# A decoder block on eight cores: the first 512 KB of x is issued by ScalarE instead of SyncE

## The diff under test

The transfer of `xa[:, 0:1]` leaves SyncE's list and stands in ScalarE's, between the column biases and the first activation. Its semaphore and its readers stay as they were, and so does the transfer of the rest of x.

```diff
-X_AFTER = (("A", 0), ("A", 3))
+X_AFTER = ("A", 3)
@@ SyncE
-                if (kind, b) in X_AFTER:
-                    i = X_AFTER.index((kind, b))
-                    c = (slice(0, 1), slice(1, KCH))[i]
-                    sp.dma_start(xa[:, c, :, :], xa_in[:, c, :, :]).then_inc(s_x[i], 16)
+                if (kind, b) == X_AFTER:
+                    sp.dma_start(xa[:, 1:KCH, :, :], xa_in[:, 1:KCH, :, :]).then_inc(s_x[1], 16)
@@ ScalarE
             a.dma_start(mod[0:1, 0:2, :], b_ada[0:2, :].unsqueeze(0)).then_inc(s_bias, 16)
+            a.dma_start(xa[:, 0:1, :, :], xa_in[:, 0:1, :, :]).then_inc(s_x[0], 16)
             act.wait_ge(s_csm, 1)
```

## What the kernel has to compute

```python
def reference(x, c, w_ada, b_ada, ...):
    h = x
    mod = jax.nn.silu(c) @ w_ada[l] + b_ada[l]
    shift1, scale1, gate1, shift2, scale2, gate2 = jnp.split(mod[:, None, :], N_MOD, axis=-1)
    xn = rmsnorm(h, g_pre1[l]) * (1.0 + scale1) + shift1
    proj = xn @ w_in[l]
    x_pool, q_lat, kv_lat, k_rope, gate_a, gate_b = jnp.split(proj, split_at, axis=-1)
    y_pool = multiscale_pool(x_pool, w_pool_group[l], pool_scale[l]) @ w_pool_o[l]
    y_mla = latent_attention(q_lat, kv_lat, k_rope, ...) @ w_mla_o[l]
    merged = jax.nn.sigmoid(gate_a) * y_pool + jax.nn.sigmoid(gate_b) * y_mla
    h = h + gate1 * rmsnorm(merged @ w_out[l], g_post1[l])
    xn2 = rmsnorm(h, g_pre2[l]) * (1.0 + scale2) + shift2
    y2 = peer(xn2, w_query[l], sub_keys1[l], sub_keys2[l], expert_u[l], expert_v[l])
    return h + gate2 * rmsnorm(y2, g_post2[l])
```

## The kernel as it stood

| what | value |
|---|---|
| time, median of 3 runs | 396.88 us (395.72 to 401.62) |
| the profiled execution: its time | 395.39 us |
| its span, slowest core | 393.0 us (cores 390.2 to 393.0) |
| PE busy | 246.5 us (63%) |
| DVE busy | 217.3 us (55%) |
| ACT busy | 105.9 us (27%) |
| moved by DMA | 126.76 MB, mean 323 GB/s |

### One profiled run, no edit

One profiled execution on the slowest core, in us unless ns is written; L12 is line 12 of the kernel. 1 busy time (PEld: TensorE's weight loads), 2 busy tenths in 40 slices (PEclk: granted clock), 3 DMA queues, 4 the chain that ended last, 5 costly groups with the idle time before them and its releaser, 6 DMA issues.

```text
span 393.0 us, 3081 instructions; the slowest of 8 cores (390.2 to 393.0 us)
## 1 busy us (share of the span) xinstructions
PE 246.5 (63%) x969; PEld 95.9 (24%) x969; DVE 217.3 (55%) x438; ACT 105.9 (27%) x292; POOL 86.0 (22%) x92
## 2 busy tenths in 40 slices
PE   0528689999752973984427566574662555666963
PEld 0528585435210222442002001010100110000110
DVE  2779728878483213170398666973349733343352
ACT  1342203122300022232207222072220622222324
POOL 4024020000000000025114443136321253322500
PEclk9956688899985897799555855657555585555698
DMA  7999999999999999999999999999999999999991
GB/s 196 316 333 319 302 358 318 339 335 343 341 339 339 336 342 333 343 329 341 334 340 337 330 330 343 324 346 328 338 337 337 333 333 329 325 334 334 332 301 57
DMA packets 18133, 126.76 MB, mean 323 GB/s; under 512 B 2035, under 2 KB 2307, under 8 KB 3523
## 3 DMA queue, kind: packets, MB, share of 16 engines
q0 software_dynamic: 9648, 67.11, 50.7%
q1 hardware_dynamic: 8290, 59.30, 45.3%
q10 hardware_dynamic: 180, 0.16, 0.1%
HBM read 126.31 MB, written 0.26 MB: 322 GB/s over the span
## 4 chain that ended last, share of the span: by engine, by line
DMA 52%; PE 23%; DVE 13%; ACT 5%; issue 3%; POOL 2%; SPq 2%; POOLq 0%; DVEq 0%
DMA raw<-in_expert_uv,eidx 29%; PE bank L874 20%; DMA ring<-in_wstream 18%; DMA raw<-in_expert_uv,last_idx 5%; DVE mod L603 3%; DVE raw L851 2%; PE bank L924 2%; SPq L341 1%; POOL raw L407 1%; ACT wd L561 1%; POOL raw L417 1%; ACT L553 1%; ACT L539 1%; ACT wg L557 1%; DVE cand L819 1%
## 5 line engine op out<-in xcount | busy, mean ns | idle before, releaser
L874 PE MATMUL bank<-raw,wd 128*64 128x512 f32 x256 | 107.7, 953 | 87.1 <-ACT wd L561 84.3
L851 DVE SCALAR_TENSOR_TENSOR raw<-raw,xn2d 128x1024 f32<-128x1024 f32 x64 | 77.9, 1224 | 93.0 <-DMA raw<-in_expert_uv,eidx 89.8
L407 POOL DMA_INDIRECT raw<-in_expert_uv,eidx x61 | 65.4, 1072 | 236.9 <-DVE eidx L826 118.7
L603 DVE SCALAR_TENSOR_TENSOR mod<-ring,csm,mod 128x512 f32<-128x512 f32 (+1 forms) x64 | 66.0, 1031 | 10.8 <-DMA ring<-in_wstream 5.3
L874 PEld LDWEIGHTS bank<-raw,wd 128*64 128x64 f32 x256 | 19.2, 191 | 173.5 <-ACT wd L561 160.3
L553 ACT ACTIVATE gel<-actv 128x1 f32<-128x1 f32 x64 | 12.9, 201 | 136.3 <-DVE raw L851 136.3
L874 PE MATMUL bank<-ring,xw 128*64 128x512 f32 (+1 forms) x80 | 26.2, 695 | 1.2 <-DMA ring<-in_wstream 1.2
L561 ACT ACTIVATE wd<-keep,wg 128x64 f32<-128x64 f32 x64 | 22.2, 347 | 2.1
L557 ACT ACTIVATE wg<-gate,gel 128x1 f32<-128x1 f32 x64 | 18.8, 294 | 2.1
L874 PE MATMUL bank<-ring,xn2T 128*64 128x256 f32 x128 | 17.2, 430 | 0.7 <-ACT xn2T L521 0.7
L924 PE MATMUL bank<-latw,xa 128*128 128x160 f32 x64 | 13.4, 377 | 5.8 <-ACT xa L450 5.8
(11 more groups left out here) (192 smaller groups left out, 264.6 us busy)
## 6 DMA issues: line engine op xcount, KB each, us to landing
ring<-in_wstream SPq DMA_DIRECT2D x50, 1024.0 KB, 18.9
latw<-in_lat_w SPq DMA_DIRECT2D x2, 832.0 KB, 26.5
tab<-in_tab SPq DMA_DIRECT2D x1, 1571.5 KB, 37.2
xa<-in_xa SPq DMA_DIRECT2D x1, 1536.0 KB, 21.1
key_sb<-in_keys SPq DMA_DIRECT2D x1, 1024.0 KB, 24.9
raw<-in_expert_uv,eidx POOLq DMA_INDIRECT x61, 20.5
xa<-in_xa SPq DMA_DIRECT2D x1, 512.0 KB, 10.2
wkT<-in_k_upT SPq DMA_DIRECT2D x1, 256.0 KB, 34.5
```

Source lines behind the costliest of these rows:

```text
L407: nc.gpsimd.indirect_dma_start(raw[:, n % NB].rearrange("p a d -> p (a d)"), None, expert_uv, index).then_inc(s_got[n % NB], 16)
L603: last = v.scalar_tensor_tensor(m, rows_in, csm[:, 2, k:k + 1], m, ALU.mult, ALU.add)
L851: v.scalar_tensor_tensor(raw[:, n % NB, 0, :], raw[:, n % NB, 0, :], 1.0, xn2d[:].rearrange("p e n -> p (e n)"), ALU.mult, ALU.mult, accum ...
L874: return nc.tensor.matmul(o, l, r, start=bool(first), stop=bool(last))
```

## Forecast, written ahead of the run

The prediction took the kernel to be bound by its transfers at the start, and summed 396.9 - 0.3 = 396.6 us, with 8 times in 10 between 394.6 and 398.6 us.

## Measured

The edit cost 0.58% of the run time.

The kernel became slower, by little but clearly: 398.45 us median of 22 runs (397.1 to 400.2) beside 396.46 us for the kernel before, also of 22 runs, the first three among them. The ratio is 1.0058, with a 95% interval of 1.0046 to 1.007, which is 2.3 us of 396.5. A ratio compares, here and in the experiments, only executions in which neither die of the chip ran longer than the other at a lower granted clock.

The account below looks back on a forecast made before the run.

Parts of the forecast that it names:

- No byte is saved, and block 1 comes sooner: Start of kernel: same bytes moved; stream block 1, which VectorE waits for 2.48 us, lands 1 to 2 us sooner.
- x lands at 10 to 13 us, within the room of TensorE's idle time: Slice of x, sharing engines from 5 us, lands at 10 to 13; TensorE's 2.44 us idle before the column sums covers that.
- the whole 32.29 us wait is for bytes in order, so a gain dies at its end, 40.8 us: VectorE's transfer wait, 8.53 to 40.82 us: the 512 KB is still ahead of its end, so the gain is about 0.
- SyncE's earlier issues fill 0.2 to 0.5 us of the first 10: First 10 us, DMA engines 74% busy: SyncE issuing earlier may fill 0.2 to 0.5 us.
- The slower case: ScalarE's queue served badly: x at about 20 us, sums slip some 6 us, ring blocks late, 401 us; over 2% slower: 0.03.

## Looking back

### Why the prediction was wrong

**The main cause.** The first 512 KB of x, which hold the window (the core's own 80 columns), arrived later: at 16.1 us instead of 10.8 in the median of the cores. VectorE, which takes its instructions in order, stood 6.4 us before the one that needed it, on core 0. What followed was late by 4 to 6 us: the second half of the modulation's scales by 4.8 us in the core median, and SyncE's next block, which waits until TensorE frees the ring place of weight block 0, by 5.7 (68.2 us instead of 62.4). The transfers, which bound this kernel (a share of about 0.99 from 60 to 300 us before), fell from a share of 0.998 to 0.897 in 70 to 80 us. 0.67 MB less was moved in 60 to 90 us, or 2.0 us at 338 GB/s, of 2.3 us lost, and it was not made up by 300 us.

Two runs show the cause. With VectorE taking modulation block 2 ahead of that instruction, and x as late as ever, the ratio to the kernel before was 1.0008, where the changed kernel had 1.0085 on a chip of nearly the same speed; in the kernel before, with x early, the same exchange was worth 0.16%. With x put late on SyncE's own queue, behind block 2, and nothing of it on ScalarE's, the ratio was 1.0093.

**No byte is saved, and block 1 comes sooner: right, and worth nothing.** VectorE's 2.48 us wait for block 1 was gone, and 18.5 MB were moved in the first 60 us in both kernels. The second queue cost no rate.

**That x lands at 10 to 13 us, within the room of TensorE's idle time: the step that failed.** x landed at 15.5 to 17.4 us. No row had given the 10 to 13 us. With x issued at 1.3 us but on ScalarE's queue it landed at 14.0 us, against 10.8 from SyncE's queue (9.9 on a chip of that run's speed). So 3 to 4 us come from the place among the transfers and about 2 from the later issue. In SyncE's list only 1 MB was ahead of x; in its own queue x shared the engines with blocks of SyncE's. While its packets moved, from 8.2 to 15.4 us in the core median of the changed kernel's trace, 1.7 MB of SyncE's queue moved beside its 0.5 MB. The Trainium skill, page "DMA: Bandwidth & Descriptors", section "Queues, rings and completion order", states that each DMA engine goes round its queues packet by packet, so a transfer alone in its queue shares instead of passing the others; the 1.7 MB beside 0.5 MB agree with that.

The room was 2.44 us, and 5.04 us of delay (core 0) went over it. The mean of the window's squares came at 21.85 instead of 18.39 us, as TensorE's sums ahead of it also took 3.54 us instead of 2.80. Then modulation block 3, at 26.78 us, took 5.70 us instead of 3.10, while GpSimd's additions (25.95 to 31.15 us) ran beside it; before, they began at 26.74, when block 3 was over. It is so on all eight cores, where block 3 took 4.8 to 6.0 us instead of 3.1. By the first shift column (L617, L618 before) core 0 was 6.07 us late. That the additions stretch VectorE's work is only read from this overlap; no run took them away. By the Trainium skill, page "SBUF — State Buffer", section "SBUF: two separate sides", a VectorE operation with two SBUF inputs and a GpSimd operation that reads SBUF exclude each other; the 5.70 us beside 3.10 agree.

**That the whole 32.29 us wait is for bytes in order, so a gain dies at its end, 40.8 us: half of it.** A gain dies there, a loss doesn't. The chain names what ended last, and VectorE was only 0.54 us ahead of that landing (the kernel before waits 0.54 us for the block at 40.91 us). So 4.02 of the 6.07 us came through to the second half of the scales, at 48.08 instead of 44.06 us; 0.54 us were covered by that wait, and 1.4 us by the window's normalisation, which took 1.09 us instead of 2.50.

**That SyncE's earlier issues fill 0.2 to 0.5 us of the first 10: not seen.** Core 0 had a DMA share of 0.81 instead of 0.74 in its first 10 us, but the mean of the eight cores was 0.768 in both.

**The slower case had the mechanism and not the chance.** It named late x, late ring blocks and 401 us, with x at 20 us and 6 us of delay. Measured were 16.1 us, 4 to 6 us and 398.45 us. It was held for unlikely because x was put at 10 to 13 us.

**Why 4 to 6 us of delay cost 2.3.** SyncE runs ahead by 8 ring places, and in the kernel before the issued transfers outlast its wait for weight block 0. The first part of a delay is covered by what is still in flight. In the changed kernel the core on which that wait ended at 66.1 us still had a DMA share of 0.99 in 70 to 80 us; from 67.4 to 69.2 us the share fell from 0.96 to 0.78, which is 1.8 us of transfers for 1.8 us of delay. With TensorE freeing that place 7 to 8 us sooner (SyncE issued at 60.5 us in the core median) the loss was 0.31%, where the changed kernel had lost 0.58% on the first chip and 0.85% on one of nearly the same speed as that run's. Beside the rest stands a second shortage, a share of 0.982 in 90 to 120 us instead of 0.996. What TensorE's new order is worth without a late x was not measured, nor what the changed kernel takes on the very chip of that run.

### What to carry to other kernels

In a kernel bound by transfers, ask of each early load how late it may be until the chain behind it frees a ring place later than the issued transfers last, and not only whether the chain of waits names it. A load on an idle queue is not ahead of what another queue has issued (14.0 us here, against 10.8 from the busy queue); where it must be early, put it in front in the busy queue. When an engine waits in order for late data, a piece of work that doesn't need the data belongs ahead of the wait: that exchange alone took nearly all of the loss away.

### What the runs showed of the hardware

A 512 KB transfer issued at 1.3 us on ScalarE's queue took 3 to 4 us longer to arrive than one issued at the same time on SyncE's queue behind 1 MB. A second queue did not change the rate of all transfers together: 18.5 MB in 60 us in the kernel before and in the changed one. The small loads of that queue suffer as well: the 8 KB of biases, issued at 3.11 us behind x, held VectorE until 12.2 to 14.6 us on the eight cores, and until 9.1 to 10.3 us where they were ahead of it.
